# Stage ends by token halves, and one ring of weight slots, in a ten-stage transformer kernel

**Trace summary.** One profiled execution on the slowest core, in us unless ns is written; L12 is line 12 of the kernel. 1 busy time (PEld: TensorE's weight loads), 2 busy tenths in 40 slices (PEclk: granted clock), 3 DMA queues, 4 the chain that ended last, 5 costly groups with the idle time before them and its releaser, 6 DMA issues.

```text
span 4025.3 us, 44089 instructions
## 1 busy us (share of the span) xinstructions
PE 3745.7 (93%) x18016; PEld 3102.4 (77%) x18016; DVE 1708.2 (42%) x3026; ACT 1361.9 (34%) x2286; POOL 275.6 (7%) x252
## 2 busy tenths in 40 slices
PE   7999998789998999899798998898999998989999
PEld 6887777678887888787677887776788877777887
DVE  3332545443324332653734333666433237653332
ACT  3222433242223222434323222445422234453221
POOL 0000002200000000002700000111000001100000
PEclk9999998989999999999799999997999999899999
DMA  4332220023332333222022332210133222102332
GB/s 133 100 94 89 71 73 1 16 74 100 94 100 79 100 95 99 74 85 63 1 74 79 99 99 77 61 61 1 53 94 100 95 72 57 32 17 84 95 99 84
DMA packets 235976, 299.24 MB, mean 74 GB/s; under 512 B 10240, under 2 KB 180352, under 8 KB 235776
## 3 DMA queue, kind: packets, MB, share of 16 engines
q1 hardware_dynamic: 235632, 295.71, 24.2%
q10 hardware_dynamic: 144, 0.72, 0.1%
HBM read 294.29 MB, written 2.10 MB: 74 GB/s over the span
## 4 chain that ended last, share of the span: by engine, by line
PE 84%; DVE 8%; ACT 5%; issue 2%; POOL 2%; DMA 0%; SPq 0%; ACTq 0%; DVEq 0%; POOLq 0%
PE ps L316 14%; PE ps L318 14%; PE ps L317 14%; PE ps L352 10%; PE ps L354 10%; PE ps L353 10%; PE ps L759 2%; PE ps L724 2%; PE ps L1011 2%; PE ps L745 1%; ACT f_AR L416 1%; POOL f_H L502 1%; DVE f_AR L2198 1%; DVE r_WS L272 1%; DVE r_X L492 1%
## 5 line engine op out<-in xcount | busy, mean ns | idle before, releaser
L272 DVE TENSOR_TENSOR r_WS<-f_W,r_WS 128x1024 fp32r<-128x1024 f32 (+2 forms) x561 | 674.3, 1203 | 1595.6 <-ACT r_WS L263 1594.6
L263 ACT CAST r_WS<-f_W 128x1024 fp32r<-128x1024 f32 (+2 forms) x561 | 576.2, 1028 | 1579.4 <-PE ps L318 806.0
L316 PE MATMUL ps<-r_X,r_WS 128*128 128x512 f32 x2464 | 964.0, 391 | 7.0 <-DVE r_WS L272 6.0
L318 PE MATMUL ps<-r_X,r_WS 128*128 128x512 f32 x2464 | 960.1, 390 | 0.0
L317 PE MATMUL ps<-r_X,r_WS 128*128 128x512 f32 x2464 | 959.6, 389 | 0.0
L316 PEld LDWEIGHTS ps<-r_X,r_WS 128*128 128x128 f32 x2464 | 463.6, 188 | 103.7 <-DVE r_WS L272 6.3
L352 PE MATMUL ps<-r_WS,r_AR 128*128 128x512 f32 x1376 | 535.6, 389 | 3.2 <-DVE r_AR L2351 1.6
L318 PEld LDWEIGHTS ps<-r_X,r_WS 128*128 128x128 f32 x2464 | 463.1, 188 | 96.7
L317 PEld LDWEIGHTS ps<-r_X,r_WS 128*128 128x128 f32 x2464 | 463.7, 188 | 95.3
L354 PE MATMUL ps<-r_WS,r_AR 128*128 128x512 f32 x1376 | 535.3, 389 | 0.0
L353 PE MATMUL ps<-r_WS,r_AR 128*128 128x512 f32 x1376 | 535.3, 389 | 0.0
(11 more groups left out here) (310 smaller groups left out, 3603.9 us busy)
## 6 DMA issues: line engine op xcount, KB each, us to landing
f_W<-in_ffn_w_gate SPq DMA_DIRECT2D x88, 512.0 KB, 3.7
f_W<-in_ffn_w_up SPq DMA_DIRECT2D x88, 512.0 KB, 3.8
f_W<-in_ffn_w_down SPq DMA_DIRECT2D x88, 512.0 KB, 3.6
f_W<-in_w_gate_up SPq DMA_DIRECT2D x88, 512.0 KB, 3.5
f_W<-in_w_down SPq DMA_DIRECT2D x44, 512.0 KB, 3.8
f_W<-in_odd_w_in SPq DMA_DIRECT2D x40, 512.0 KB, 3.8
f_W<-in_even_w_in SPq DMA_DIRECT2D x24, 512.0 KB, 3.7
f_W<-in_w_in SPq DMA_DIRECT2D x20, 512.0 KB, 3.6
```

The source lines that it names most:

```text
L263: q.e.copy(M.split_of(t)[0], M.raw_of(t)).then_inc(*q.up("w_hi", t))
L272: q.e.tensor_tensor(l, M.raw_of(t), h.bitcast(F32), ALU.subtract).then_inc(*q.up("w_lo", t))
L316: q.e.matmul(bank, wh[:, k - k0, js], x[0][:, k, :], start=(k == 0), stop=False)
L318: mm = q.e.matmul(bank, wl[:, k - k0, js], x[0][:, k, :], start=False, stop=(k == nk - 1))
```

**Old kernel.**

| | before |
|---|---|
| time, median of 3 (lowest to highest) | 4027.86 us (4026.98 to 4030.89) |
| profiled execution, time / span | 4027.49 us / 4025.3 us |
| TensorE busy (products) | 3745.7 us, 93% |
| VectorE, ScalarE, GpSimd busy | 1708.2, 1361.9, 275.6 us |
| mean granted TensorE clock | 0.951 |
| HBM read | 294.29 MB, 74 GB/s over the span |

**Task.**

```python
f = swiglu(rmsnorm(h, nw[0]), ffn_w_gate[layer, 0], ffn_w_up[layer, 0], ffn_w_down[layer, 0])
h = h + FFN_RES_SCALE * rmsnorm(f, nw[1])     # first six stages; the last four add f without a norm
u = rmsnorm(h, nw[2])                         # the next stage's input
```

**Change tried.** Weight tiles now have one ring of six slots: the raw tile lands in the low half, the high part is written beside it, and the low part overwrites the raw tile; a load waits until TensorE has used the slot's old tile. Four tiles instead of two are held for the last product (HOLD). The norms run one block after the other as each block's product ends; blocks 0 and 1 are transposed in the middle of block 3's product, and blocks 2 and 3 ahead of the fourth tile of the next stage. That stage uses its first four tiles on tokens 0 to 255 and then again on tokens 256 to 511. The join's spare mean and epsilon steps on VectorE move into the square root's scale and bias.

```diff
-RAW = 4
-SPL = 3
+SLOTS = 6
-HOLD = 2
+HOLD = 4
...
-        q.wait_ge(f"w_raw{t % RAW}", t)
-        if t >= SPL:
-            q.wait_ge("w_used", t - SPL)
+        q.wait_ge(f"w_raw{t % SLOTS}", t)
...
+def norm_act(q, M, n, m):
...
+    q.e.activation(xn_of(M, n)[:, m, 0:512], M.ps("acc", n, "o1", m)[:, :], ACT.Square,
+                   accum_out=M.ss1[:, m:m + 1]).then_inc(*q.up("j_sq1", n, m))
...
+    q.e.activation(M.rt[:, m:m + 1], M.ss1[:, m:m + 1], ACT.Sqrt, bias=M.ss0[:, m:m + 1],
+                   scale=1.0 / (D * f2)).then_inc(*q.up("j_rt1", n, m))
...
+def turned_pe(q, M, n, h):
...
+    for m in (2 * h, 2 * h + 1):
+        for f in range(8):
...
+            mm = q.e.transpose(M.banks[b][:, c0:c0 + P], xn_of(M, n)[:, m, f * P:(f + 1) * P], M.IDN)
...
+def join_act(q, M, n):
+    t = q.tile + (HOLD if n >= 0 else 0)
+    if n >= 0:
+        split_hi(q, M, t)
+    q.tile = t
+    for m in range(4):
+        norm_act(q, M, n, m)
+        if m == 2:
+            turned_act(q, M, n, 0)
+        split_hi(q, M, t + 1 + m if m != 2 else t + 2)
+        next_act(q, M, n, m)
+        split_hi(q, M, t + 1 + m)
+    if n < 9:
+        q.e.activation(M.wm, M.rp(0, 1), ACT.Silu)
+    turned_act(q, M, n, 1)
...
+    t0 = q.tile
+    q.tile += nk // 2
+    held = nk - 2 * HOLD
+    for k in range(held):
+        for m in range(4):
+            product(m, k, t0 + k // 2)
+    for m in range(4):
+        for k in range(held, nk):
+            if m == 3 and k == held + HOLD:
+                turned_pe(q, M, n, 0)
+            product(m, k, t0 + k // 2)
...
+def first_cols(q, M, n, x, specs, ring, freed, after=None):
...
+    for h in range(2):
+        for i in range(4):
+            tag, f0 = specs[i // 2]
+            t = t0 + i
+            if h == 0 and i == 3:
+                turned_pe(q, M, n - 1, 1)
...
+                    xs = [v[:, k, h * 256:h * 256 + 256] for v in x]
...
+                    q.wait_ge("j_xl", n - 1, k, h)
...
-        if t >= RAW:
-            q.wait_ge("w_lo", t - RAW)
+        if t >= SLOTS:
+            q.wait_ge("w_used", t - SLOTS)
```

More of the change, by code:

```diff
@@ L32 @@
 R_N = R_L + 2 * L_N
-K_ID, K_TRI, K_ONE, K_LOW, K_CAUS, K_R64, K_R32, K_SEL, K_N = (0, 128, 256, 384, 512, 1024, 1088, 1120, 1128)
+K_ID, K_TRI, K_ONE, K_LOW, K_CAUS, K_R64, K_R32, K_SEL, K_EPS, K_N = (0, 128, 256, 384, 512, 1024, 1088, 1120, 1126, 1128)
 E_M1, E_LV, E_CM, E_N = 0, 128, 896, 1408
@@ L117, in __init__ @@
         self.a, self.out = a, out
-        plan = (("H", 4 * D), ("X", 8192), ("W", RAW * SLOT), ("WS", SPL * 2 * SLOT), ("AR", 25088), ("CP", C_N + 7),
+        plan = (("H", 4 * D), ("X", 8192), ("WS", SLOTS * 2 * SLOT), ("AR", 25088), ("CP", C_N + 7),
                 ("RP", R_N + 4), ("KC", K_N), ("WR", D), ("SM", 1600))
@@ L128, in put @@
             return nc.alloc_sbuf_tensor_at(name, [P, size[where]], dt, offset=place[where])
+        size["W"], place["W"] = size["WS"], place["WS"]
         Ht, self.X, self.W, self.AR, self.CPt, self.RPt, self.KCt, self.WR, self.SMt = (
@@ L136, in __init__ @@
         self.XL = self.Xr[:, 4096:8192].rearrange("p (f s) -> p f s", s=S)
-        self.XN = self.AR[:, 0:4096].rearrange("p (m d) -> p m d", m=4)
+        self.XNs = {kind: self.AR[:, at:at + 4096].rearrange("p (m d) -> p m d", m=4) for kind, at in (
+            ("ffn", 11264), ("even", 10240), ("odd", 0), ("mix", 8192))}
         self.SC = self.AR[:, 20480:25088]
@@ L141, in __init__ @@
         self.small = 0
-        self.ss8, self.ss4, self.ss42, self.rst, self.wm = (self.sm(n) for n in (8, 4, 4, 8, 1))
+        self.ss0, self.ss1, self.rt, self.ss2, self.rst, self.wm = (self.sm(n) for n in (4, 4, 4, 4, 8, 1))
         self.st_nm, self.st_l, self.st_r = self.sm(24), self.sm(24), self.sm(24)
@@ L182, in raw_of @@
         src, nk, width = self.tiles[t]
-        o = t % RAW * SLOT
+        o = t % SLOTS * 2 * SLOT
         return self.W[:, o:o + nk * width]
@@ L187, in split_of @@
         src, nk, width = self.tiles[t]
-        o = t % SPL * 2 * SLOT
-        return self.WS[:, o:o + nk * width], self.WS[:, o + SLOT:o + SLOT + nk * width]
+        o = t % SLOTS * 2 * SLOT
+        return self.WS[:, o + SLOT:o + SLOT + nk * width], self.WS[:, o:o + nk * width]
     def weights(self, t):
@@ L373, in pe_turn, with has_row, junk_of, xn_of @@
                 mm.then_inc(*q.up(tag, n, f))
[L379 to L384, removed]
+def has_row(M, n):
+    return n >= 0 and M.kinds[n]["row"] is not None
+def junk_of(M, n):
+    kind = M.kinds[n]["kind"]
+    return [M.AR[:, 4096:4608], M.AR[:, 4608:5120]] if kind == "odd" else M.scr[5:7] if kind == "ffn" else M.scr[0:2]
+def xn_of(M, n):
+    return M.XNs["odd" if n < 0 else M.kinds[n]["kind"]]
+def half0_act(q, M, n):
+    if not has_row(M, n):
         return
-    tmps = tmps_of(M, n)
+    junk = junk_of(M, n)
     for m in range(4):
@@ L389, in act_square0 @@
         if m >= 2:
-            q.wait_ge("j_sq", n, m - 2, 0)
-        q.e.activation(tmps[m % 2], M.ps("acc", n, "o0", m)[:, :], ACT.Square,
-                       accum_out=M.ss8[:, 2 * m:2 * m + 1]).then_inc(*q.up("j_sq", n, m, 0))
+            q.wait_ge("j_sq0", n, m - 2)
+        q.e.activation(junk[m % 2], M.ps("acc", n, "o0", m)[:, :], ACT.Square,
+                       accum_out=M.ss0[:, m:m + 1]).then_inc(*q.up("j_sq0", n, m))
     q.e.activation(M.wm, M.rp(0, 1), ACT.Sqrt)
[L396 to L400, removed]
-        for m in range(4):
[L402 to L423, removed]
@@ new lines, in half0_dve @@
+def half0_dve(q, M, n):
+    if has_row(M, n):
+        f2 = M.kinds[n]["factor"] ** 2
+        q.wait_ge("j_sq0", n, 3)
+        q.e.tensor_scalar(M.ss0, M.ss0, 1.0 / (D * f2), EPS / f2, ALU.mult, ALU.add).then_inc(*q.up("j_ms", n))
+    else:
+        for m in range(4):
+            hv = M.H[:, m, 0:512]
+            q.wait_ge("acc", n, "o0", m)
+            q.e.tensor_tensor(hv, M.ps("acc", n, "o0", m)[:, :], hv, ALU.add).then_inc(*q.up("j_h0", n, m))
+def norm_act(q, M, n, m):
+    if not has_row(M, n):
+        return
+    f2 = M.kinds[n]["factor"] ** 2
+    q.wait_ge("acc", n, "o1", m)
+    q.e.activation(xn_of(M, n)[:, m, 0:512], M.ps("acc", n, "o1", m)[:, :], ACT.Square,
+                   accum_out=M.ss1[:, m:m + 1]).then_inc(*q.up("j_sq1", n, m))
+    q.wait_ge("j_ms", n)
+    q.wait_ge("j_sq1", n, m)
+    q.e.activation(M.rt[:, m:m + 1], M.ss1[:, m:m + 1], ACT.Sqrt, bias=M.ss0[:, m:m + 1],
+                   scale=1.0 / (D * f2)).then_inc(*q.up("j_rt1", n, m))
@@ new lines, in norm_dve @@
+def norm_dve(q, M, n, m):
+    if n < 0:
+        return
+    if not has_row(M, n):
+        hv = M.H[:, m, 512:D]
+        q.wait_ge("acc", n, "o1", m)
+        q.e.tensor_tensor(hv, M.ps("acc", n, "o1", m)[:, :], hv, ALU.add).then_inc(*q.up("j_h0", n, m, 1,
+                                                                                         also=(("j_h1", n, m),)))
+        return
+    xn = xn_of(M, n)
+    q.wait_ge("j_rt1", n, m)
+    q.e.reciprocal(M.rst[:, 4 + m:5 + m], M.rt[:, m:m + 1]).then_inc(*q.up("j_rs1", n, m))
+    q.wait_ge("j_rs1", n, m)
+    q.wait_ge("row", n)
+    for h in (1, 0):
+        hs = slice(h * 512, (h + 1) * 512)
+        q.e.scalar_tensor_tensor(xn[:, m, hs], M.ps("acc", n, f"o{h}", m)[:, :], M.rst[:, 4 + m:5 + m], M.WR[:, hs],
+                                 ALU.mult, ALU.mult).then_inc(*q.up("j_nb", n, m, h))
+    q.wait_ge("j_nb", n, m, 0)
+    q.e.tensor_tensor(M.H[:, m, 0:512], M.H[:, m, 0:512], xn[:, m, 0:512], ALU.add).then_inc(*q.up("j_h0", n, m))
@@ L424, in join_act, with join_pool, next_act @@
+def join_pool(q, M, n):
+    if not has_row(M, n):
+        return
+    for m in range(4):
+        q.wait_ge("j_nb", n, m, 1)
+        q.e.tensor_tensor(M.H[:, m, 512:D], M.H[:, m, 512:D], xn_of(M, n)[:, m, 512:D],
+                          ALU.add).then_inc(*q.up("j_h1", n, m))
+def next_act(q, M, n, m):
     if n == 9:
         return
[L426 to L432, removed]
@@ L435, in join_dve @@
[L435 to L487, removed]
@@ new lines, in next_act @@
+    xn = xn_of(M, n)
+    if n < 0:
+        q.wait_ge("in")
+    else:
+        q.wait_ge("j_h0", n, m)
+        q.wait_ge("j_h1", n, m)
+        q.wait_ge("acc", n, "o1", m)
+    q.e.activation(xn[:, m, :], M.H[:, m, :], ACT.Square, accum_out=M.ss2[:, m:m + 1]).then_inc(*q.up("j_sq2", n, m))
+    q.wait_ge("j_sq2", n, m)
+    q.e.activation(M.ss2[:, m:m + 1], M.ss2[:, m:m + 1], ACT.Sqrt, bias=M.kc(K_EPS, 1),
+                   scale=1.0 / D).then_inc(*q.up("j_rt2", n, m))
+    q.wait_ge("j_rs2", n, m)
@@ new lines, in next_act, with next_dve @@
+    q.e.mul(xn[:, m, 0:512], M.H[:, m, 0:512], M.rst[:, m:m + 1]).then_inc(*q.up("j_xa", n, m))
+def next_dve(q, M, n, m):
+    if n == 9:
+        return
+    q.wait_ge("j_rt2", n, m)
+    q.e.reciprocal(M.rst[:, m:m + 1], M.ss2[:, m:m + 1]).then_inc(*q.up("j_rs2", n, m))
+    q.wait_ge("j_rs2", n, m)
```

(201 more changed lines are left out.)

**Outcome.** Faster: a run takes 3.1% less time than it did.

| | before | after |
|---|---|---|
| time, median (lowest to highest) | 4027.42 us (4025.84 to 4030.89) | 3903.34 us (3901.63 to 3904.32) |
| ratio, 95% interval | | 0.969 (0.9676 to 0.9703) |
| span of the profiled execution | 4025.3 us | 3902.5 us |
| TensorE busy / not busy | 3745.7 / 279.6 us | 3715.5 / 187.0 us |
| mean granted TensorE clock | 0.951 | 0.969 |

The span fell by 122.8 us: 92.6 us of it are idle time of TensorE, and 30.2 us are busy time, although TensorE executes 768 products more.

What follows compares the result with a forecast made beforehand. The prediction took TensorE to be bound by waiting for ScalarE, VectorE and GpSimd at nine stage ends. It summed -98 + 13 + 8 - 3 = -80 us, from 4027.9 to about 3946 us, 8 in 10 within 3918 to 3985.

Steps and rivals of the forecast that it cites:

- the waits go: At nine stage ends, TensorE's 98 us of waits ahead of the transposes get hidden under products, leaving 13 us.
- The block chain: At stage ends, the new norm chain takes 6 us per block; blocks 0 and 1 are normed in time.
- The cost of the split products: In eight stages, 96 products split to 256 tokens add 1 us per stage, 8 us in all.
- the sum: Whole kernel: -98 + 13 + 8 - 3 = -80 us, from 4027.9 to about 3946 us.
- the new norm: At the kernel's start, the initial norm saves perhaps 3 us.
- The way to slower: At nine stage ends, late third and fourth tiles make TensorE wait 13 us instead of 11; about 4054 us; slower 0.05.

Runs made afterwards that it cites:

- the better placed spare transposes: Kernel before with identity transposes filling stage-end waits: 56 (34) ahead of block 0, 12 (8) ahead of further blocks, 8 ahead of some fifth transposes; 4034.52 against 4027.74 us.

**Why the forecast was right in its mechanism and too small.**

The main cause: at the nine stage ends TensorE waited 98.0 us for two norms, and now waits 4.8 us, because the last output products and the first products of the next stage run while the norms do. As it no longer stands still, its granted clock stays at 1.00 there instead of falling to 0.50, and the 320 transposes are busy 41.7 instead of 77.5 us. Idle time fell by 92.6 us, busy time of the transposes by 35.8 us, all other busy time rose by 5.6 us: together the 122.8 us by which the span fell.

- **That the waits go was right.** The forecast took 98 us of waits at the stage ends and left 13 us of them; 4.8 us stayed. The whole gain needs both parts of the change: without the token halves in the next stage the kernel took 3994.74 us, and with two held tiles instead of four 3949.86 us, against 3903.34 us. Either way idle time and slow transposes came back together.
- **The block chain was sized well**: estimated at 6 us, it takes 6.43 us, and blocks 0 and 1 are normed when TensorE comes to transpose them.
- **The cost of the split products was sized about right**: the first products of the next stage, done on 256 tokens twice, were to cost 8 us; all busy time other than the transposes rose by 5.6 us.
- **The step that failed is the sum, which had no term for the transposes.** It took the waits away and left, without saying so, the 288 transposes of the stage ends at the 0.216 us, start to start, that they took behind a wait. They take 0.109 us. The slow ones could be read in the old trace, from their mean duration of 415 ns and a granted clock of 0.50 around them. Spare transposes set into the old kernel's waits showed that this is the clock and not the new order: in the old order 6 real ones took 1.49 us at 0.50, and 14 took 1.69 us at 1.00.
- **The sum, term by term.** The span fell by 42.8 us more than the 80 us of the sum. 35.8 us of that are the transposes, 8.2 us the smaller waits at the stage ends, and 2.4 us the other busy time. Against it stand 1.8 us at the kernel's start, where the new norm was to save 3 us and TensorE's idle time in the first 60 us fell by 1.2 us (from 23.1 to 21.9 us), and 1.8 us more of idle time elsewhere. (The forecast also slipped by 2 us in adding up: 4027.9 less 80 is 3948, not 3946.)
- **What the clock alone is worth in time stays open.** The 35.8 us divide the span; they do not say what the kernel would lose if only the transposes went back to half clock, since other waits would then shrink. With each transpose done twice, about the time that they would take at half clock, the changed kernel took 3923.4 us, 20 us more for 31 us of work. So some 20 us is an estimate of the clock's own share, and no run set the clock back by itself.
- **The old kernel did not get faster by a full clock filled in.** Spare transposes held its clock at 1.00 through the first stage end, and it took 4034.52 instead of 4027.74 us. Some stood ahead of the last block's real transposes, and the first products then waited longer for the copies XL (8.8 us in all, against 3.5 us), so what the clock alone is worth there stays open too.
- **The way to slower did not come.** The forecast's fear was that, with four of six slots held, the next stage's third and fourth tiles come too late. They were split in time: no wait of TensorE for a split tile is over 1.5 us. The ring of slots alone took 4023.28 instead of 4026.72 us.
- **Not run by themselves** are the shortened norm steps and the transposes' new place in the middle of block 3's product.

The Trainium skill (TensorE: Matmul & The Clock Gate, "What's actually happening") says that the half-rate clock is the default state and that activity releases it; the traces agree, with a granted 0.50 after the wait in the first stage end of the kernel before and 1.00 again after the run of 20 transposes.

**What to carry to other kernels.**

When a wait of TensorE is taken away, look at the granted clock behind it: here the work that followed a long wait was recorded at half clock, and its time shrank together with the wait. Chains of small steps between two stages were best covered from both sides, by the last products of one stage kept block by block and the first of the next on part of the tokens: without the second 91 us of the 124 us were lost, with half the tiles held for the first 47 us. Filler work kept the clock up here, but where it stood ahead of the last real input it cost what it saved: the kernel before took 6 and 7 us longer with it.

**What the runs showed of the hardware.**

Float32 transposes of 128 by 128 start 0.109 us apart at a granted 1.00 and 0.216 us apart at 0.50. Transposes alone held the clock: in the kernel before with the better placed spare transposes TensorE did nothing else between 390.8 and 413.3 us, with gaps of up to 1.24 us, and the granted clock stayed at 1.00. Without the token halves, products of 512 columns behind a wait went 0.43 us apart at a granted 0.50 (414 to 416 us) and 0.23 us apart at 1.00 (418 to 420 us).

The granted clock is not to be trusted at the kernel's very start. There it reads 1.00 in the changed kernel (20 to 22 us), while the first eight transposes start 0.217 us apart ((1.94 - 0.42) / 7), the pace seen elsewhere at 0.50.
